# A transformer block with experts: the output projection as weight chunks, sample values spread by DMA, variance by column groups

### What does this kernel compute?

```python
def mixer(u, conv_buf, ret_state, pos, log_gamma, w_in, conv_w, ret_gn, w_o):
    proj = u @ w_in                                   # 1024 -> 3584
    gb, gc, hc, q, k, v, g = jnp.split(proj, cuts, axis=-1)
    yc, new_buf = short_conv(gc * hc, conv_buf, conv_w)
    yc = gb * yc
    o, s_new = retention(rope(q), rope(k) * RET_DK ** -0.5, v, ret_state, log_gamma)
    oc = o - jnp.mean(o, axis=-1, keepdims=True)
    o = oc * lax.rsqrt(jnp.mean(oc * oc, axis=-1, keepdims=True) + EPS)
    o = o * ret_gn * jax.nn.silu(g)
    return jnp.concatenate([yc, o], axis=-1) @ w_o, new_buf, s_new

def block(...):
    m, new_buf, new_state = mixer(rmsnorm(h, g_mix), ...)
    h = h + m
    h = h + hier_moe(rmsnorm(h, g_ffn), ...)   # group softmax, top 1 of 4; expert softmax, top 2 of 8
    gate = jax.nn.sigmoid(rmsnorm(h, g_ple) @ w_ple_gate)
    return h + (p @ w_ple_proj) * gate, new_buf, new_state
```

### What does the change do?

- The output projection becomes eight more chunks of the same ring (`wo`, 128 output features each, features on partitions, all 520 tokens at once). Its input is split into high and low parts chunk by chunk; the chunks of the convolution now come before those of the gate `g`. The residual is the transposed input, loaded again; it is added there, squared on ScalarE and summed on VectorE, and transposed back to rows by `tp`.
- The router's logits are made from the same features by narrow matmuls, tokens on partitions (`lg`, 40 of them in three jobs); the scale of the norm is applied afterwards, and the gain of the norm is applied to the gathered rows in `evac_rows`, which moves from ScalarE to VectorE.
- The sample values are spread over the partitions by a DMA through DRAM (`v_wide`) in place of eight matmuls (`vb`).
- The variance of the heads (`ms`, 20 matmuls of one column) becomes `vs`, eight matmuls that write 32 partitions for each head.
- The expert weights that are loaded ahead are issued at other points; the last ones wait for the first gather. The load of the final gain moves behind the first pair of experts. Two small outputs are put in order on the host.

```diff
-    jobs += scores(2) + [("k", 3)] + sums(2) + [("g", 0)] + scores(3) + [("vb", 0), ("vb", 1), ("g", 1)] + sums(3)
-    jobs += [("vb", b) for b in range(2, 5)] + [("g", 2)] + [("vb", b) for b in range(5, NB)] + [("g", 3), ("so", 0)]
...
+    jobs += scores(2) + [("k", 3)] + sums(2) + [("gc", 0)] + scores(3) + [("hc", 0)] + sums(3)
     conv = [(kind, c) for c in range(CC) for kind in ("gc", "hc", "gb")]
...
+    between = [("so", 0), ("ot", 0)] + [("mn", h) for h in range(H)] + [("vs", 0)]
+    for n, job in enumerate(conv[2:]):
+        jobs += [job] + (between[n - 2:n - 1] if n >= 2 else [])
+    jobs += [("rv", 0), ("rv", 1), ("g", 0), ("rv", 2), ("rv", 3)] + [("g", h) for h in range(1, H)]
+    for c in range(KD):
+        jobs += [("wo", c)] + ([("tp", c - 1)] if c else []) + [("lg", n) for n in range(2) if c == LG_KS[n][-1] + 1]
+    jobs += [("lg", 2), ("ss", 1), ("tp", KD - 1), ("pp", 0), ("pp", 1),
+             ("tot", 0), ("rk", 0), ("pp", 2), ("ix", 0), ("pp", 3), ("pp", 4)]
...
+LG_KS = ((0, 1, 2, 3), (4, 5), (6, 7))
+MIXED = [("gb", c) for c in range(CC)] + [("g", h) for h in range(H)]
+VB_AT = {("gc", 0): (0, 1), ("hc", 0): (2,), ("gb", 0): (3, 4, 5), ("gc", 1): (6, 7)}
...
# SyncE
+            sp.wait_ge(pe_jobs, HEAD.pe(("wo", KD - 1)))
+            load_first(3, 4)
+            load_spare(0, 1)
+            load_spare(1, 0)
+            sp.wait_ge(pe_jobs, HEAD.pe(("tp", KD - 1)))
+            load_spare(0, 2)
+            load_first(5)
+            sp.wait_ge(xn_stored, 16 * NT)
+            load_spare(0, 3)
+            sp.wait_ge(xg_loaded[0], 16)
+            sp.wait_ge(pe_jobs, HEAD.pe(JOBS[-1]))
+            load_spare(1, 1)
+            sp.wait_ge(route_done, 1)
+            load_spare(1, 2)
...
# GpSimd
+            pool.dma_start(v_few.rearrange("o (b c) -> (o b) c", b=NB), v_rows[0:NB, NT - 1, :]).then_inc(v_few_stored, 16)
+            pool.wait_ge(v_few_stored, 16)
+            pool.dma_start(v_wide, v_few.to_broadcast([P, NB * H * P]).rearrange("p (b c) -> p b c", b=NB)).then_inc(
+                v_wide_loaded, 16)
...
+            for t, (r0, m) in enumerate(TILES):
+                pool.wait_ge(xn_made, t + 1)
+                pool.dma_start(xn_rows[r0:r0 + m, :], xn[t][0:m, :]).then_inc(xn_stored, 16)
...
             pair_of_experts(0, True)
+            pool.wait_ge(pe_jobs, HEAD.pe(JOBS[-1]))
+            pool.dma_start(g_fin_b, a["g_final"].to_broadcast([P, D])).then_inc(late_loaded, 16)
...
# ScalarE
+                if kind == "wo":
+                    act.wait_ge(dve_jobs, HEAD.done("D", ("wo", c)))
...
+                    nc.scalar.activation(sq[c % 2] if c else sq_sum, uT[:, c, :], ACT.Square).then_inc(h_squared, 1)
...
+                elif kind == "tp":
+                    at = slice(c * P, (c + 1) * P)
+                    nc.scalar.activation(xh[:, 0:4, at], b[:, 0:SEQ].rearrange("p (t c) -> p t c", t=4), ACT.Copy)
+                    nc.scalar.activation(xh[0:NB, 4, at], b[0:NB, SEQ:SEQ + P], ACT.Copy).then_inc(act_jobs, 1)
+                    if c == KD - 1:
...
+                        for t, (r0, m) in enumerate(TILES):
+                            nc.scalar.activation(xn[t][0:m, :], xh[0:m, t, :], ACT.Copy,
+                                                 scale=stats[0:m, 10 + t:11 + t]).then_inc(xn_made, 1)
# VectorE
+            def mix_low(k):
+                dve.wait_ge(mix_high, k + 1)
+                V.tensor_tensor(mix_lo[:, k, :], mixT[:, k, :], mix_hi(k), ALU.subtract).then_inc(mix_split, 1)
...
+                    dve.wait_ge(xt_again[c // 4], 16)
+                    V.tensor_tensor(uT[:, c, :].rearrange("p (b c) -> p b c", b=2),
+                                    uT[:, c, :].rearrange("p (b c) -> p b c", b=2), halves(b), ALU.add).then_inc(
+                                        dve_jobs, 1)
...
# TensorE
-                    for h in range(H):
-                        for t, (r0, m) in enumerate(TILES):
-                            last = mm(b[0:m, h * NT + t:h * NT + t + 1], qk[:, H + h, r0:r0 + m], meanw[:, 0:1],
-                                      start=True, stop=True)
+                    for half in range(2):
+                        for h in range(H):
+                            last = mm(halves(b)[32 * h:32 * h + 32, half, :], meanw[:, 0:32],
+                                      qk[:, H + h, half * HALF:(half + 1) * HALF], start=True, stop=True)
                 elif kind == "rv":
                     pe.wait_ge(head_rstd, 1)
-                    for t in range(NT):
-                        last = spread(b, head_std[:, c * NT + t:c * NT + t + 1], t)
+                    for half in range(2):
+                        last = mm(halves(b)[:, half, :], ident[:, 32 * c:32 * c + 1].to_broadcast([P, P]),
+                                  head_std[:, half * HALF:(half + 1) * HALF], start=True, stop=True)
...
+                elif kind == "tp":
+                    after("D", ("wo", c))
+                    for t, (r0, m) in enumerate(TILES):
+                        last = tr(b[0:m, t * P:(t + 1) * P], uT[:, c, r0:r0 + m], ident[:, :])
                 elif kind == "lg":
...
+                    after("D", ("wo", LG_KS[c][-1]))
+                    for t, (r0, m) in enumerate(TILES):
+                        for k in LG_KS[c]:
+                            last = mm(b[0:m, t * NR:(t + 1) * NR], uT[:, k, r0:r0 + m], w_r[:, k, :],
+                                      start=(k == LG_KS[c][0]), stop=(k == LG_KS[c][-1]))
```

More of the change, by code:

```diff
@@ L80 @@
+    return jobs
+LG_KS = ((0, 1, 2, 3), (4, 5), (6, 7))
+READERS = dict(ss="A", rb="D", q="AD", k="AD", v="A", vt="A", g="D", so="D", ot="D", scA="D", scB="D", kt="D",
+               pv="A", st="A", mn="DA", vs="A", rv="D", gc="D", hc="D", gb="D", wo="D", tp="A", lg="D",
                pp="A", rk="D", tot="D", ix="D", u="D", pa="A", pb="A", pg="A")
 JOBS = job_list()
-CHUNKS = [j for j in JOBS if j[0] in ("q", "k", "v", "g", "gc", "hc", "gb")]
+CHUNKS = [j for j in JOBS if j[0] in ("q", "k", "v", "g", "gc", "hc", "gb", "wo")]
@@ L190, in build @@
         region_z = sb("region_z", [P, 2128])
[L191 to L192 removed]
+        trig = sb("trig", [P, 2 * T])
+        cos_t, sin_t = trig[:, 0:T], trig[:, T:2 * T]
         region_d = sb("region_d", [P, H * SEQ])
@@ L246, in build, with mix_hi @@
         st_out = temp[:, 3584:4096].rearrange("p (h e) -> p h e", h=H)
[L249 to L255, removed]
+        sq = [region_q[:, i * T:(i + 1) * T] for i in range(2)]
+        sq_sum = region_q[:, 2 * T:3 * T]
+        part_logit = region_q[:, 3 * T:3 * T + NT * NR].rearrange("p (t c) -> p t c", t=NT)
+        ret_hi = at_r("ret_hi", H * T, region_v_at)[:, :].rearrange("p (k t) -> p k t", k=H)
+        conv_hi = at_r("conv_hi", CC * T, region_q_at + 8 * T * 4)[:, :].rearrange("p (k t) -> p k t", k=CC)
+        mix_lo = at_r("mix_lo", KD * T, region_m_at)[:, :].rearrange("p (k t) -> p k t", k=KD)
+        def mix_hi(k):
+            return conv_hi[:, k, :] if k < CC else ret_hi[:, k - CC, :]
         gate_hi = [at_r(f"gate_hi{i}", UNIT, ring_at + slot * UNIT * 4)[:, :]
@@ L276, in build @@
         zc = [region_z[:, 1040 + i * 538:1040 + (i + 1) * 538] for i in range(2)]
[L277 to L281, removed]
+        xn = [region_q[:, at:at + D] for at in (8 * T, 8 * T + D, 8 * T - 2 * D, 8 * T - D)] + [region_v[:, 0:D]]
+        g_fin_b = trig[:, 0:D]
+        pT = trig[:, :].rearrange("p (k t) -> p k t", k=2)
         cursor = [0]
@@ L353, in build @@
         xt_loaded = [sem(f"xt_loaded{i}") for i in range(4)]
-        x_loaded = [sem(f"x_loaded{i}") for i in range(2)]
+        xt_again = [sem(f"xt_again{i}") for i in range(2)]
         chunk_loaded = [sem(f"chunk_loaded{i}") for i in range(WIN_SLOTS)]
-        wo_loaded = [sem(f"wo_loaded{i}") for i in range(3)]
         u_high, squared, sum_ready = sem("u_high"), sem("squared"), sem("sum_ready")
-        silu_g, head_rstd, conv_hi_ready = sem("silu_g"), sem("head_rstd"), sem("conv_hi_ready")
+        silu_g, head_rstd, ret_made = sem("silu_g"), sem("head_rstd"), sem("ret_made")
+        v_few_stored, v_wide_loaded, state_done = sem("v_few_stored"), sem("v_wide_loaded"), sem("state_done")
+        mix_high, mix_split = sem("mix_high"), sem("mix_split")
+        h_squared, sq_added = sem("h_squared"), sem("sq_added")
+        xn_made, xn_stored = sem("xn_made"), sem("xn_stored")
         pp_loaded = sem("pp_loaded")
@@ L437, in _ @@
                 load_chunk(n)
-            sp.dma_start(cos_t[:, :], a["cos"]).then_inc(rope_loaded, 16)
-            sp.dma_start(sin_t[:, :], a["sin"]).then_inc(rope_loaded, 16)
+            sp.dma_start(cos_t, a["cos"]).then_inc(rope_loaded, 16)
+            sp.dma_start(sin_t, a["sin"]).then_inc(rope_loaded, 16)
             for n in range(4, WIN_SLOTS):
                 load_chunk(n)
[L442 to L456, removed]
             def load_first(*units):
@@ L461, in load_first, with load_spare @@
```

(148 more changed lines are left out.)

299 lines of the change are left out of this document (65 added, 234 removed).

### Where does the old version spend its time?

The page is one execution under the profiler, slowest core; times in us unless marked ns, Lnnn a source line. Parts: engine busy times, 40 slices in busy tenths (PEclk is TensorE's granted clock), DMA queues, the critical chain, the costliest instruction groups (busy, mean ns, idle before and its releaser), DMA issues.

```text
span 896.0 us, 10676 instructions
## 1 busy us (share of the span) xinstructions
PE 737.5 (82%) x4203; PEld 436.2 (49%) x4203; DVE 254.6 (28%) x427; ACT 197.6 (22%) x295; POOL 101.2 (11%) x162
## 2 busy tenths in 40 slices
PE   6999999999899768999877777777777777773796
PEld 6988878999768423333222222222222222221585
DVE  6455454556622460000000000000000000003875
ACT  6343211321212221111010010101011010103566
POOL 0400000000000111112212111121211112110000
PEclk9999999989999988999999999999999999998899
DMA  9712143412521756999999999999999999994301
GB/s 365 281 58 71 48 153 119 165 45 75 222 86 48 287 199 273 377 424 426 426 426 425 426 428 423 428 427 424 427 426 428 425 426 428 424 429 198 142 26 71
DMA packets 30400, 255.44 MB, mean 285 GB/s; under 512 B 6066, under 2 KB 6610, under 8 KB 16280
## 3 DMA queue, kind: packets, MB, share of 16 engines
q1 hardware_dynamic: 22464, 236.64, 63.9%
q0 software_dynamic: 7040, 16.90, 5.0%
q10 hardware_dynamic: 864, 1.45, 0.4%
HBM read 248.19 MB, written 15.04 MB: 294 GB/s over the span
## 4 chain that ended last, share of the span: by engine, by line
PE 45%; DMA 39%; DVE 5%; issue 2%; ACT 1%; SPq 1%; ACTq 0%; DVEq 0%; POOLq 0%; POOL 0%
DMA arena<-in_w_exp 35%; PE ps L1490 14%; PE ps L1700 11%; PE ps L1621 5%; PE ps L1812 4%; PE ps L1716 2%; DMA arena<-in_w_ple_gate 2%; PE ps L1503 1%; PE ps L1584 1%; DMA region_u<-xn_rows,gcol 1%; PE ps L1556 1%; PE ps L1637 1%; PE ps L1574 1%; SPq L505 1%; PE ps L1788 1%
## 5 line engine op out<-in xcount | busy, mean ns | idle before, releaser
L1700 PE MATMUL ps<-arena,region_u 128*64 128x512 f32 x992 | 226.5, 600 | 59.2 <-DMA arena<-in_w_exp 58.5
L1700 PEld LDWEIGHTS ps<-arena,region_u 128*64 128x64 f32 x992 | 69.9, 137 | 214.4 <-issue 138.4
L1490 PE MATMUL ps<-u_hi,w_hi 128*128 128x260 f32 x448 | 132.4, 296 | 11.2 <-DVE w_low L1114 8.5
L1339 DVE TENSOR_TENSOR region_u<-region_u,ps 128x256 f32<-128x256 f32 x32 | 13.5, 421 | 437.0 <-ACT region_u L849 437.0
L1490 PE MATMUL ps<-u_lo,w_hi 128*128 128x260 f32 x448 | 129.7, 289 | 0.0
L1490 PE MATMUL ps<-u_hi,w_low 128*128 128x260 f32 x448 | 129.4, 289 | 0.0
L1716 PE MATMUL ps<-arena,region_u 128*64 128x512 f32 x512 | 116.9, 598 | 10.7 <-DMA arena<-in_w_exp 5.5
L1490 PEld LDWEIGHTS ps<-u_hi,w_hi 128*128 128x128 f32 x448 | 87.6, 196 | 14.4 <-issue 12.6
L1490 PEld LDWEIGHTS ps<-u_hi,w_low 128*128 128x128 f32 x448 | 87.6, 196 | 0.0
L1490 PEld LDWEIGHTS ps<-u_lo,w_hi 128*128 128x128 f32 x448 | 87.6, 195 | 0.1
L639 POOL DMA_INDIRECT y_rows<-region_v,scol x32 | 33.8, 1057 | 380.2 <-ACT region_v L853 370.7
(11 more groups left out here) (296 smaller groups left out, 779.1 us busy)
## 6 DMA issues: line engine op xcount, KB each, us to landing
arena<-in_w_exp SPq DMA_DIRECT2D x94, 2048.0 KB, 24.0
arena<-in_w_in SPq DMA_DIRECT2D x28, 512.0 KB, 3.5
arena<-in_w_ple_gate SPq DMA_DIRECT2D x2, 2048.0 KB, 23.6
region_q<-in_xt SPq DMA_DIRECT2D x4, 520.0 KB, 6.4
xh<-in_x SPq DMA_DIRECT2D x1, 2048.0 KB, 21.5
arena<-in_state_ret POOLq DMA_DIRECT2D x2, 1024.0 KB, 11.1
out_ret_s<-arena POOLq DMA_DIRECT2D x2, 1024.0 KB, 4.2
arena<-in_w_o SPq DMA_DIRECT2D x1, 2048.0 KB, 8.1
```

The lines of the kernel that those rows point to most:

```text
L1490: last = mm(halves(out)[:, half, :], w[:, k, :], u[:, k, cols], start=(k == 0 and s == 0), stop=(k == KD - 1 and s == 2))
L1700: last = mm(ps[side * 64:side * 64 + 64, 2 + b, :], xv[:, k // 4, k % 4, :], rows(k % 4 * 2 + side), start=(k == 0), stop=(k == KD - 1))
```

### How long did it take before?

| stretch, us | what | TensorE busy, us | VectorE busy, us | granted clock | DMA share |
|---|---|---|---|---|---|
| 0 to 117 | values, queries, keys, scores | 104.61 | 62.47 | 1.00 | 0.43 |
| 117 to 185 | gates, states, first part of the convolution | 68.00 | 37.73 | 0.94, 1.00 | 0.44, 0.35 |
| 185 to 237 | variance, rest of the convolution | 48.27 | 32.56 | 0.93 | 0.18 |
| 237 to 305 | output projection, router | 65.38 | 20.04 | 0.98 | 0.37 |
| 305 to 339 | routing, first gather | 20.52 | 21.85 | 0.80 | 0.68 |
| 348 to 815 | experts | 367.89 | 27.07 | 1.00 | 1.00 |
| 815 to 896 | combination, gate, final norm | 54.13 | 52.88 | 0.87 | 0.23 |

### What was expected?

It took TensorE's queue, then VectorE's routing and one gather, to bound the time to the first expert, and saturated DMA after it. 7.7 + 4 + 1 + 2.5 + 4 + 4.5 - 1, about 22.5 us off 899.3, gave 877 us, 866 to 890.

### What happened to the run time?

The edit saved 3.1% of the run time.

The changed kernel took 871.01 us (median of 4 executions, 869.94 to 872.15), the kernel before, on the same chip, 899.54. The ratio is 0.9685, with a 95% interval of 0.9673 to 0.9697: 28.5 us less. The profiled execution took 869.94 us, with a span of 868.1.

What follows compares the result with a forecast made beforehand.

Steps and rivals of the forecast that it cites:

- the first gather: After routing: 8.39 us beside loading weights before, it now runs ahead of them, 4.5 us saved.
- The first step: From 348 to 815 us expert weights keep all DMA queues busy, so bringing the first expert forward shortens the end.
- the load of the final gain: Among the expert weights: it moves into the saturated stream and costs 1 us.
- the spreading matmuls: Ahead of the projection: the eight matmuls spreading the sample values go, 7.7 us saved.
- the variance and the slow chunk behind it: Ahead of the projection: variance 5.14 to about 3.5 us, chunk behind it 8.24 to 5.74, together 4 saved.
- the spreads of the roots: Ahead of the projection: spreading the heads' roots over the partitions saves about 1 us.
- the wait ahead of the projection: Some 3.5 us after TensorE's last chunk; a conversion per chunk should hide most of it, 2.5 saved.
- From the projection to the logits: 69.2 us before; forecast about 63 plus 2 for a lower clock, 4 saved.
- the forecast clock loss: Between projection and logits: 2 us for a lower clock behind the narrow router matmuls.
- The forecast way to end slower: Clock stays down through the projection, 20 us more, and stored rows hold the gather: 902 us; chance of slower 0.08.
- The rows stored behind 7 MB of weights: Ahead of the first gather, in the slower case: storing the normalized rows holds the gather another 5 us.

### Why was the prediction right, and where its terms were off?

The main cause is that TensorE, whose queue is the path up to routing, has less to do there: from the scores of the last head to the start of routing it is busy for 169.8 us, before for 187.8, in part because fewer chunks run at a lowered clock (granted 0.99 over this stretch, before 0.96). With the eight spreading matmuls of the sample values put back alone the kernel took 11.3 us more, with the variance by one-column matmuls 5.5. The second cause is the first gather, which ran ahead of the weight loads: put beside them again it cost 5.6 us. The prediction was 877 us against a measured 871.0: 28.5 us gained where 22.5 were forecast.

The first step was that the expert weights keep DMA busy from the first expert to the end, so that whatever brings that expert forward comes off the total. That held. The next weight loads are issued when the first expert's first 32 matmuls have ended, at 317.43 us, before at 347.84. From there to the end it took 550.7 us, and 550.6 to 551.2 in the five experiments on the changed kernel; in the kernel before it took 548.2, and 548.5 with its sample tile cut down. The forecast had 1 us here for the load of the final gain. That load adds 0.5 MB to a stream of 420 GB/s, 1.3 us by that estimate; what makes up the rest of the 2.5 was not tried. Against it stand 1.6 us that were not forecast: the first expert's 32 matmuls took 7.11 us at a granted clock of 1.00, before 8.73 at 0.81. That the two leave 0.9, near the forecast 1, is luck.

Up to the projection the prediction added 7.7 us for the spreading matmuls, 4 for the variance and the slow chunk behind it, 1 for the spreads of the roots (matmuls that copy each head's root over the partitions) and 2.5 for the wait ahead of the projection, 15.2 in all. The projection began 21.5 us earlier, of which 1.5 had been gained before the scores of the last head, ahead of what the change takes out; in the six traces of the changed order these scores began anywhere from 110.88 to 112.48 us. The other 20.0 are the terms that were mis-sized. By the rows of the two traces the spreading matmuls gave 7.5 us and the spreads of the roots 1.1, about as forecast. The variance gave 4.0: it was priced at 3.5 us, as eight matmuls one after another, and occupied TensorE for 1.1. The 15 chunks of this stretch gave 5.2 (91.9 us before, 86.7 after) where only the 2.5 behind the variance had been forecast: the chunk behind the last spreading matmuls, 7.45 us at a granted clock of 0.77 and not 5.74, had been left out, and several chunks behind other small jobs were 0.2 longer. Put back alone in the changed kernel the spreading matmuls slowed two chunks in this way, so the 11.3 us are more than they had cost before. The wait ahead of the projection, 3.7 us in the trace where the prediction read 3.5, went altogether, since each chunk's input is split while the next chunk runs; but a wait came that the prediction didn't have: the reciprocal of the roots now runs over 520 columns and took 3.41 us, and TensorE stood 1.6 for it. That leaves 2.1 of the forecast 2.5.

Variance and spreads of the roots put back together cost 5.5 us, where 5 had been forecast. That this is so near is partly luck: in that run one chunk behind the router matmuls was 1.5 us faster and the first expert's matmuls 1.7 slower than in the changed kernel, at granted clocks of 1.00 for 0.77 and 0.81 for 1.00, and neither job is part of what was put back.

The Trainium skill, on its page "TensorE: Matmul & The Clock Gate", Part 3 (Packing small matmuls), says that the array can be addressed in tiles of 32 by 32, that matmuls in different tiles run concurrently, and that an output's group of 32 PSUM partitions is its column tile. This case agrees: the variance's 16 records took 1.1 us, 0.07 each, where 8 records of the same 260 columns that write all partitions took 1.75 to 1.99, at least 0.22 each.

From the projection to the logits the prediction had about 63 us and 2 for the clock. It took 62.8 (215.3 to 278.08), with router matmuls of 8.0 us for the forecast 10, and one chunk behind the first 40 of their records at 7.45 us and a granted clock of 0.77, the forecast clock loss. That loss is not a fixed cost: in three of the six traces with this order the same chunk took 5.93 us at 1.00. But routing did not start at the logits. Four tables of 8 to 64 KB, issued with 5 MB of weights, landed 6.4 to 8.4 us after their issue, where they had taken 1.8 to 2.2 us with the weights held back; VectorE stood 4.5 us. The prediction had no such wait, so of 4 us forecast for this stretch only 2.9 came. With the weights held until the tables had landed the changed kernel took 868.2 us, 2.8 less. Of the 4.8 us by which the indices were then ready earlier, 0.6 went to the storing of the normalized rows and 1.6 to the rest of the way to the first expert, where the gather took 5.24 us.

The first gather, forecast to save 4.5 us by running ahead of the weights and not beside them, did: from routing to the first expert 27.7 us and not 32.1. With 2 MB of weights, and 1.3 MB more behind them, put beside it again the kernel took 876.6 us, 5.6 more.

The page "DMA: Bandwidth & Descriptors" of the Trainium skill, in "Issuing engines are not separate DMA queues", says that transfers from any issuing engine run on the same 16 DMA engines and interleave. This case agrees: tables and gather came from GpSimd, the weights from SyncE, and the gather that had landed within 3.3 us of its issue stood on the chain for 7.32 us with weights beside it.

The forecast way to end slower had two parts. The clock did not stay down through the projection: one chunk of eight was slow, and the granted clock of the projection was 0.97. The rows stored behind 7 MB of weights did not hold the gather: the last of them took 16.7 us to land, but it was there at 300.2 us, 3.1 before the indices.

With spreading matmuls, variance and gather all undone the kernel took 891.1 us, so 20.1 of the 28.5 us are theirs. Of the other 8.6 (by the kernel before of the same runs) the separate tile of the 8 sample tokens is probably the largest part: cutting 60 of its 64 matmuls from the kernel before saved 7.4 us. How much of it the changed kernel keeps beside its tables' wait was not tried.

### What carries over to other kernels?

When one engine's queue is the whole path to the next stage, price a small matmul by its own time plus what the clock costs the work behind it: here 7.45 us of eight spreading matmuls cost 11.3 when they were put back. Give a handful of odd rows no tile of their own if they can ride along as extra columns of the main product; here such a tile of 8 rows was worth up to 7.4 us. Before issuing megabytes of prefetch, look for the small transfers that the next step waits for, and let them land first; here that was worth 2.8 us for the tables and 5.6 for the gather.

### What did the runs show of the hardware that was not expected?

- Eight matmuls of 260 columns that write four different groups of 32 partitions occupied TensorE for 1.1 us, in 16 records of 390 ns in the mean; eight records of the same width that write all partitions took 1.75 to 1.99 us (the spreads of the roots).
- VectorE's reciprocal of 128 x 520 float32 took 3.41 us; a sum of the same shape took 0.70 us, and the reciprocal of 128 x 5 took 0.19.
- A store of 32 KB took 16.7 us to land while some 7 MB of weights were being loaded, and a table of 8 KB 7.5 beside 5 MB; the same table took 1.8 us with the weights held back.
- The same work met different clocks from trace to trace, and a comparison of two single traces carries this. The chunk behind the first 40 router records took 7.31 to 7.49 us at a granted clock of 0.77 to 0.80 in three traces of the changed order and 5.93 at 1.00 in the three others; the first expert's 32 matmuls took 7.11 us at 1.00 in two traces and 8.73 to 9.05 at 0.78 to 0.81 in the six others, the kernel before among them.
